# Expert rows fetched for 32 tokens times 4 experts, with the second table 42 beats behind the first

## The chip, the core and the metric

The kernel runs on one core of one Trainium2 chip. Times are device microseconds of one launch. The kernel before took 3191.5 us (median of 3 runs, 3190.24 to 3193.45). Engines: PE (matrix products), DVE (vector), ACT (activation functions), POOL (here it issues the gathers), SP (issues the other transfers). Each engine runs its own instruction list in order, and waits on semaphores that the others raise.

## The reference

Two sequences of 512 tokens, width 1024, float32, go through one encoder layer: a mixer (pooling branch and long-convolution branch) and then a block of retrieved experts, in which every token takes 8 heads x 16 = 128 experts out of 16384. Both outputs end in an RMS norm.

```
xn = rmsnorm(x);  h = x + mix(pool(xn), hyena(xn)) @ w_o
s = (rmsnorm(h) @ wq) . keys            # 8 heads, 2 x 128 scores
idx, gate = top 16 of 16 x 16 sums per head      # 128 experts per token
u_g = take(u_tab, idx);  v_g = take(v_tab, idx)  # rows of 1024 floats
act = gelu(sum_d u_g[t,e,d] xb[t,d]) * gate
out = h + sum_e act[t,e] v_g[t,e,:]
```

## The kernel before

**Tiles.** The 1024 tokens are 8 tiles of 128. Tiles 0, 1, 5, 6, 7 are *gathered* (`GATHERED`): for each of the 128 experts of a token its row of U and of V is fetched by an indirect DMA, 128 rows of 4 KB per fetch. Tiles 2, 3, 4 are *dense* (`DENSE`): they are multiplied with all 16384 rows of both tables, in 128 steps.

**Stages.** `first_sequence` runs the mixer and the scores of sequence 0. `second_and_experts` then does everything else in one block: the mixer of sequence 1 (class `Pre`, its units walked through by each engine), routing, the gathered tiles, the one-hot gates of the dense tiles ("chunks", L1535), and then the dense steps, each a *product* (U side, 8 matmuls, L1547) and, per four steps, six *jobs* (V side, 4 matmuls each, L1563).

**Beats.** The order of this block is written out by a counter `n`, the beat, that every engine's code runs through. U row n (of 640 = 5 tiles x 128 experts) is fetched at beat n by POOL (`fetch_u`, L1473), and DVE multiplies it with the tokens and sums it (`dot`, L1792). V row n is fetched at beat n + LAG (`fetch_v`, L1483), with LAG = 134. Four V rows make a *quad* on PE (`quad`, L1584): for each row a matmul with a diagonal matrix of that row's activations, added up in PSUM. The ring of U rows has 6 places and that of V rows 7; POOL waits before a fetch until the place is free, so a V fetch that waits also holds back the U fetches behind it.

**A U row before** holds, on partition t, the row of expert e of token t. A tile's activations are complete when all its 128 U rows have been multiplied. Then ACT applies the gelu, DVE the gates (`weigh`), PE turns the 128 x 128 result (`turn_act`) and DVE puts it on the diagonals (`set_diag`). This is why V has to stand more than 128 beats behind U.

**What else is tied to beats.** The units of sequence 1 are placed by `tick_of`: one tick (1.5 us of planned work) per beat up to LAG, then two ticks per beat up to beat 640, then one. They end at beat LAST = 248. The dense steps are spread evenly over the ticks from the last chunk (beat 279) to 16 ticks before the last beat: first product at beat 285, last job at beat 750 of 774. In PE's list the first product stands behind 152 V rows and the last job behind 616.

**Memory.** Some buffers of the mixer (`p.y`, `p.zt`, `p.kf0`, `p.kf`, `p.prods`) lie in the ring of V rows and in the diagonal buffer, which is free until V starts.

Of the kernel before, what the change touches and what calls it, by code (L numbers as in the profile page):

```python
# [22 lines left out]
P = 128  # L23
# [1189 lines left out]
def second_and_experts(nc, dram, R, small, handed, out):  # L1213

    NU, NV, NSC, NW, NO = 6, 7, 4, 3, 6
    Q, GJ = 4, 4
    ROWS = NG * P
    LAG = P + 6
# [13 lines left out]
    LAST = beat_of(probe / US, LAG, ROWS)  # L1232
    TURNED = beat_of(sum(Pre.span([u], ()) for u in units if u[0] not in ("q", "s")) / US, LAG, ROWS)
# [7 lines left out]
    assert 191 < LAST and LAST + 13 < 2 * P + GAP and LAST + 12 < P * 2 + 7 and LAST + 128 < 3 * P  # L1241
    CHUNK_AT = [GATED_AT[2] + 3 + 3 * c for c in range(EARLY // 2)]
# [20 lines left out]
    with ExitStack() as ctx:  # L1263
# [22 lines left out]
        gate_t, gate_n = [m.sb(f"gate_t{b}", [P, P]) for b in range(2)], [m.sb(f"gate_n{b}", [P, P]) for b in range(2)]  # L1286
# [7 lines left out]
        h, gain_f = place(56, D), place(60, D)  # L1294
# [9 lines left out]
        row_ps, tr_ps, act_ps = turn_ps[:, 0:P], turn_ps[:, P:512], turn_ps[:, P:2 * P]  # L1304
# [16 lines left out]
        p.y = v_all[:, 0:4].rearrange("p a (b c) -> p (a b) c", b=2)  # L1321
        p.zt = v_all[:, 4:6].rearrange("p a (b c) -> p (a b) c", b=2)
        p.kf0 = v_all[:, 6, 0:C]
        spare = diag[:].rearrange("p q c -> p (q c)")
        p.prods = [spare[:, b * L:(b + 1) * L] for b in range(4)]
        p.kf = [spare[:, (2 + b) * D:(3 + b) * D].rearrange("p (a c) -> p a c", a=2) for b in range(2)]
# [9 lines left out]
            "const_in", "xt_in", "acc_in", "h_in", "scored", "rows_done", "rows_turned", "rows_t_done", "steps", "steps_r0", "steps_r1", "dot_done"))  # L1336
        exp_done, gel_done, act_done, act_turned, diag_done, v_used, lead_done, gate_done = (m.sem(f"e_{n}") for n in (
# [8 lines left out]
        for n in range(CHUNK_AT[EARLY]):  # L1346
            while unit < len(units) and p.begin[units[unit]] <= tick_of(n, LAG, ROWS) * US:
# [17 lines left out]
        ADD_AT = [P * (g + 2) + 7 for g in range(NG)]  # L1365
        assert ADD_AT[-1] < END

        @block.sync
        def _(sp):
            def load_x(g):  # L1370
                tt = GATHERED[g]
                if g >= 2:
                    sp.wait_ge(dot_done, (g - 1) * P)
# [655 lines left out]
```

## Time and profile before

| | us |
|---|---|
| time shown, median of 3 | 3191.5 |
| the profiled execution's own time | 3190.53 |
| its span, first to last instruction | 3188.7 |
| first U fetch | 602.9 |
| first V fetch | 875.8 |
| first dense product, last dense product, last dense job (start) | 1502.7, 3087.0, 3128.1 |

A row of the view by stretch gives, for each engine, how long it was busy in that stretch, the share of full speed that was granted to PE's clock, the mean busy share of the 16 DMA engines and what they moved. "L1584" is line 1584 of the kernel. "A <- B: 16.6, 9, 4.3" in a list of waits says that A stood idle for 16.6 us in total, 9 times, 4.3 us at most, until B released it.

### The profile page before, as it was taken

What the parts mean: (1) busy time and instruction counts of PE and PEld (TensorE: products, weight loads), DVE (VectorE), ACT (ScalarE), POOL (GpSimd) and SP (SyncE); (2) the same over time, 40 slices, a digit from 0 to 9 for tenths busy, and PEclk for the clock granted to TensorE, in tenths of its full rate; (3) what the DMA queues carried; (4) which work ended last, traced back from release to release, by engine and by line L of the source; (5) the groups of instructions that cost most, each with busy time, mean ns of one, the idle gap of its engine ahead of it and who ended that gap; (6) DMA issues with size and microseconds to landing.
All of it is one profiled execution on the core that took longest, in us unless ns stands there. A gap on an engine that the chain in (4) does not pass through costs nothing.

```text
span 3188.7 us, 29076 instructions
## 1 busy us (share of the span) xinstructions
PE 2882.7 (90%) x10143; PEld 1442.5 (45%) x10143; DVE 1634.5 (51%) x3861; ACT 557.7 (17%) x1191; POOL 1552.4 (49%) x1335
## 2 busy tenths in 40 slices
PE   6999989757799979956899999999999999999995
PEld 4656647423334445533344444444444444443331
DVE  5331126797987646884555645555545344441111
ACT  4111123100115556663000000000000000000000
POOL 3112113356565536646665656555655555543343
PEclk9999999879899989977999999999999999999998
DMA  4332363498899999999999999999999999997886
GB/s 148 110 107 73 95 226 115 179 346 310 294 376 357 381 354 356 379 335 409 383 393 370 399 362 389 386 382 383 388 380 370 384 379 382 374 385 279 290 290 228
DMA packets 338537, 998.64 MB, mean 313 GB/s; under 512 B 31095, under 2 KB 109687, under 8 KB 335832
## 3 DMA queue, kind: packets, MB, share of 16 engines
q0 software_dynamic: 184320, 671.17, 55.4%
q1 hardware_dynamic: 152344, 300.45, 26.5%
q10 hardware_dynamic: 1728, 25.17, 1.9%
q8 instruction: 81, 1.33, 0.2%
q14 instruction: 64, 0.52, 0.0%
HBM read 950.26 MB, written 46.40 MB: 313 GB/s over the span
## 4 chain that ended last, share of the span: by engine, by line
PE 61%; DMA 8%; DVE 6%; POOL 3%; issue 2%; ACT 1%; SPq 0%; ACTq 0%; DVEq 0%; POOLq 0%
PE job_ps L1563 20%; PE wide_ps L1547 19%; PE v_ps L1584 9%; DMA v_rows<-in_peer_v,row_t 4%; PE job_ps L657 3%; PE wide_ps L657 2%; POOL u_row L1473 2%; PE gate_ps L657 2%; DVE u_row L1792 2%; DMA u_row<-in_peer_u,row_u 1%; PE wide_ps L1535 1%; DMA hand<-tmp_gates 1%; PE job_ps L635 1%; POOL v_rows L1483 1%; PE gate_ps L1535 1%
## 5 line engine op out<-in xcount | busy, mean ns | idle before, releaser
L1483 POOL DMA_INDIRECT v_rows<-in_peer_v,row_t x640 | 681.3, 1065 | 766.9 <-PE v_ps L1584 601.1
L1473 POOL DMA_INDIRECT u_row<-in_peer_u,row_u x640 | 749.6, 1171 | 365.1 <-DVE dots L1792 185.1
L1792 DVE CUSTOM_DVE_ANT_0 u_row<-u_row,x_tile 128x1024 f32<-128x1024 f32 x640 | 771.4, 1220 | 130.1 <-DMA u_row<-in_peer_u,row_u 127.6
L1547 PE MATMUL wide_ps<-hand,arena 128*128 128x384 f32 x2048 | 688.3, 490 | 0.0
L1563 PE MATMUL job_ps<-arena 128*128 128x512 f32 x1536 | 687.6, 596 | 0.0
L1547 PEld LDWEIGHTS wide_ps<-hand,arena 128*128 128x128 f32 x2048 | 385.0, 190 | 321.6 <-issue 83.5
L1563 PEld LDWEIGHTS job_ps<-arena 128*128 128x128 f32 x1536 | 287.5, 190 | 369.9 <-issue 340.9
L1584 PE MATMUL v_ps<-v_rows,diag 128*32 128x512 f32 x2560 | 373.6, 620 | 67.0 <-DMA v_rows<-in_peer_v,row_t 66.9
L1830 DVE TENSOR_TENSOR arena<-arena,job_ps 128x512 f32<-128x512 f32 x192 | 131.8, 686 | 492.8 <-PE job_ps L1563 492.6
L927 POOL TENSOR_TENSOR exact<-arena,exact 128x1024 fp32r<-128x1024 f32 x48 | 116.7, 2435 | 435.1 <-ACT exact L669 435.1
L1685 ACT ACTIVATE hand<-wide_ps 128x384 f32<-128x384 f32 x128 | 62.8, 490 | 1496.7 <-PE wide_ps L1547 1496.7
L1818 DVE TENSOR_TENSOR arena<-hand 128x384 f32<-128x384 f32 x128 | 71.2, 557 | 372.7 <-ACT hand L1685 355.4
L1584 PEld LDWEIGHTS v_ps<-v_rows,diag 128*32 128x32 f32 x2560 | 74.8, 111 | 313.7 <-issue 193.2
L99 PE MATMUL pre_ps<-exact 128*128 128x512 f32 x384 | 159.5, 415 | 2.1 <-DVE exact L817 2.1
L657 PE MATMUL wide_ps<-hand 128*128 128x512 f32 x288 | 136.6, 631 | 26.2 <-PEq L89 19.6
L100 PE MATMUL pre_ps<-exact 128*128 128x512 f32 x384 | 151.7, 395 | 0.0
L101 PE MATMUL pre_ps<-exact 128*128 128x512 f32 x384 | 151.3, 394 | 0.0
L657 PE MATMUL job_ps<-hand 128*128 128x512 f32 x320 | 141.2, 596 | 0.0
L1657 ACT ACTIVATE arena<-arena,gate_t,gate_n 128x128 f32<-128x128 f32 x320 | 127.4, 483 | 0.9
L657 PEld LDWEIGHTS wide_ps<-hand 128*128 128x128 f32 x288 | 57.6, 204 | 100.2 <-issue 96.7
L1649 ACT ACTIVATE arena<-iota,sel_t 128x128 f32<-128x128 f32 x320 | 97.5, 391 | 2.3 <-ACT arena L1672 2.3
L657 PEld LDWEIGHTS job_ps<-hand 128*128 128x128 f32 x320 | 60.3, 191 | 74.3 <-issue 74.3
(287 smaller groups left out, 2387.6 us busy)
## 6 DMA issues: line engine op xcount, KB each, us to landing
arena<-in_peer_ut SPq DMA_DIRECT2D x128, 512.0 KB, 9.7
arena<-in_peer_v SPq DMA_DIRECT2D x128, 512.0 KB, 9.3
hand<-tmp_gates SPq DMA_DIRECT2D x32, 768.0 KB, 22.3
tmp_gates<-arena ACTq DMA_DIRECT2D x10, 2048.0 KB, 10.9
arena<-in_w_in SPq DMA_DIRECT2D x32, 512.0 KB, 3.5
hand<-in_w_in SPq DMA_DIRECT2D x32, 512.0 KB, 6.8
u_row<-in_peer_u,row_u POOLq DMA_INDIRECT x640, 8.7
v_rows<-in_peer_v,row_t POOLq DMA_INDIRECT x640, 8.5
```

Source lines behind the costliest of these rows:

```text
L99: pe.matmul(out, w_lo, m_hi, start=first, stop=False)
L100: pe.matmul(out, w_hi, m_lo, start=False, stop=False)
L101: return pe.matmul(out, w_hi, m_hi, start=False, stop=last)
L657: return pe.matmul(out, self.w_raw[r][:, c], moving[0][:, k], start=first, stop=last)
L1473: pool.indirect_dma_start(u_row[n % NU][:], None, dram["peer_u"], bass.IndirectOffsetOnAxis(row_u[g % 2][:, e:e + 1], 0)).then_inc(u_in[n ...
L1483: pool.indirect_dma_start(v_row[n % NV], None, dram["peer_v"], bass.IndirectOffsetOnAxis(row_t[g % 3][:, t:t + 1], 0)).then_inc(v_in[n % N ...
L1547: last = pe.matmul(wide[j % 2][:, 0:TD], uw[j % NW][:, k * P:(k + 1) * P], x_t[:, k], start=k == 0, stop=k == KD - 1)
L1563: last = pe.matmul(job_ps[q % 2][:], actd[g % 2][:, jj, d * P:(d + 1) * P], vw[j % NO][:, half * 512:(half + 1) * 512], start=jj == 0, sto ...
L1584: last = pe.matmul(v_ps[half][32 * q:32 * q + 32, :], diag[:, q, 32 * c:32 * c + 32], v_row[r % NV][:, half * 512:(half + 1) * 512], start ...
L1657: last = act.activation(hot_b[c % 2][:, v], hot_b[c % 2][:, v], ACT.Relu, bias=gate_t[d % 2][:, t0 + v:t0 + v + 1], scale=gate_n[d % 2][:, ...
L1792: dve.tensor_tensor_reduce(out=u_row[n % NU][:], in0=u_row[n % NU][:], in1=xb[g % 2][:], scale=1.0, scalar=0.0, op0=ALU.mult, op1=ALU.add, ...
L1830: dve.tensor_tensor(part, part, job_ps[q % 2][:], ALU.add).then_inc(summed, 1)
```

## The change

- A U fetch now takes the rows of 4 experts of 32 tokens. Partition 32 j + u of fetch (quarter s, column c) holds expert 32 j + c of token 4 u + s. After 32 fetches a quarter of a tile (32 tokens, all experts) is complete, and gelu, gates, turn and diagonal are done per quarter: 20 times in place of 5, on 32 columns.
- LAG is 42 in place of 134. V rows are taken in the order of the quarters.
- The token tile that U rows are multiplied with is laid out per quarter, each token four times: 20 loads of four 32-partition pieces in place of 5 loads.
- The row numbers and the gates are rearranged for this by 16 small matmuls each (`by_quarter`), once per gathered tile; the U fetches of a tile wait for that.
- The units of sequence 1 are spread with a constant rate per beat after beat 42 (`now`), 1.57 ticks per beat, to the same last beat within one (247). The dense steps go from beat 284 to 659 of 682.
- The mixer buffers move from the V ring and the diagonals into the arena; the ring of score tiles has 2 places in place of 4; the tile of h has a place of its own and is loaded earlier.

In all, POOL's list now goes from U rows alone to U and V in turn 92 U rows earlier. Of POOL's list at the start of the block, before (`u_row`, `v_rows`: a fetch of U, of V; `diag`: the diagonals; the arena memset clears padding):

```order
L1486 MEMSET arena 128x528
L1473 DMA u_row<-in_peer_u,row_u 128x1024 x130
L1490 MEMSET diag 128x4096
L1473 DMA u_row<-in_peer_u,row_u 128x1024 x5
L1483 DMA v_rows<-in_peer_v,row_t 128x1024
```

and the same place now:

```order
L1501 MEMSET arena 128x528
L1502 MEMSET diag 128x4096
L1488 DMA u_row<-in_peer_u,row_u 128x1024 x43
L1498 DMA v_rows<-in_peer_v,row_t 128x1024
L1488 DMA u_row<-in_peer_u,row_u 128x1024
```

The first V fetch stands behind 43 U fetches in place of 135. At the other end, POOL's list closes with 43 V fetches in a row in place of 135.

Of PE's list, before, around the end of the inverse transform of sequence 1 (L594 the forward transform, L605 the inverse one, 32 matmuls, L657 the mixer's projections):

```order
L594 MATMUL gate_ps<-v_rows,arena 128x512 x4
L605 MATMUL wide_ps<-arena,v_rows 128x512 x2
L605 MATMUL job_ps<-arena,v_rows 128x512 x2
...
L657 MATMUL gate_ps<-hand 128x512 x8
L657 MATMUL wide_ps<-hand 128x512 x8
L611 MATMUL wide_ps<-arena,s_pool_w 128x512
```

and the same place now (L1531 the small matmuls of `by_quarter`, L1525 the turn of the row numbers, L1617 the quads; x8 is one quad of four V rows):

```order
L594 MATMUL job_ps<-arena 128x512 x4
L1617 MATMUL v_ps<-v_rows,diag 32x512 x8
L594 MATMUL job_ps<-arena 128x512 x4
L594 MATMUL gate_ps<-arena 128x512 x4
L605 MATMUL wide_ps<-arena 128x512 x2
L605 MATMUL job_ps<-arena 128x512 x2
...
L1531 MATMUL turn_ps<-row_f,s_ident 32x32 x16
L1525 MATMUL turn_ps<-s_ident,row_f 128x128
L1617 MATMUL v_ps<-v_rows,diag 32x512 x16
L1531 MATMUL turn_ps<-gate,s_ident 32x32 x16
```

Quads now stand between the units of the transform, where there were none, but not within the inverse one: two quads of it come together behind it.

Of PE's list, before, where the dense work ends (L1547 products, L1563 jobs, L1584 quads):

```order
L1547 MATMUL wide_ps<-hand,arena 128x384 x8
L1584 MATMUL v_ps<-v_rows,diag 32x512 x16
L1563 MATMUL job_ps<-arena 128x512 x4
L1584 MATMUL v_ps<-v_rows,diag 32x512 x8
...
L1584 MATMUL v_ps<-v_rows,diag 32x512 x48
```

and now (L1575 products, L1591 jobs, L1617 quads, L1602 the turn of a quarter's activations):

```order
L1575 MATMUL wide_ps<-hand,arena 128x384 x8
L1617 MATMUL v_ps<-v_rows,diag 32x512 x8
L1602 MATMUL turn_ps<-s_ident,act_e 32x32 x4
L1617 MATMUL v_ps<-v_rows,diag 32x512 x8
L1591 MATMUL job_ps<-arena 128x512 x8
...
L1617 MATMUL v_ps<-v_rows,diag 32x512 x48
```

The last job stands behind 616 V rows in both lists, six quads before the end. The first product stands behind 240 V rows now, in place of 152: 88 V rows have moved from the dense part of PE's list to the part ahead of it. Behind the first product PE's list now also has 4 x 16 + 12 x 4 = 112 small matmuls (L1531, L1602) in place of the last three 128-wide turns of activations.

The diff, cut to its core:

```diff
-    NU, NV, NSC, NW, NO = 6, 7, 4, 3, 6
+    NU, NV, NSC, NW, NO = 6, 7, 2, 3, 6
-    LAG = P + 6
+    QT = 32
+    LAG = QT + 10
...
+    LAST = 2 * P - 9
+    RATE = (probe / US - LAG) / (LAST - LAG)
+    now = lambda n: (min(n, LAG) + RATE * max(0, n - LAG)) * US
+    GEL_AT = [DOT_AT[QT * h + QT - 1] + 1 for h in range(4 * NG)]
+    X_AT = [DOT_AT[QT * (h - 1) + 4] if h >= 2 else 0 for h in range(4 * NG)]
+    ADD_AT = [P * (g + 1) + LAG + 1 for g in range(NG)]
...
-        p.y = v_all[:, 0:4].rearrange("p a (b c) -> p (a b) c", b=2)
-        p.zt = v_all[:, 4:6].rearrange("p a (b c) -> p (a b) c", b=2)
+        p.y, p.zt, p.kf0 = at(80, KD, L), at(40, LT, L), at(48, C)
...
+            def load_x(h):
+                tt = GATHERED[h // 4]
+                if h >= 2:
+                    sp.wait_ge(dot_done, (h - 1) * QT)
+                for j in range(4):
+                    sp.dma_start(xb[h % 2][QT * j:QT * (j + 1), :],
+                                 dram["xn2"][:, tt * D:(tt + 1) * D].rearrange("(u s) d -> s u d", s=4)[h % 4]
+                                 ).then_inc(x_in[h % 2], 16)
...
-                t = i % Q * 32 + i // Q
+                t = i % Q * 32 + i % QT // Q * 4 + i // QT
...
+            def by_quarter(out_ps, src):
+                for j in range(4):
+                    part = slice(QT * j, QT * (j + 1))
+                    for s_ in range(4):
+                        last = pe.matmul(out_ps[part, QT * s_:QT * (s_ + 1)], quarter[:, s_], src[:, part], start=True, stop=True)
+                return last
...
+            def turn_act(h):
+                s_ = h % 4
+                pe.wait_ge(act_done, h + 1)
+                turn_free()
+                for j in range(4):
+                    part = slice(QT * j, QT * (j + 1))
+                    last = pe.matmul(act_ps[part, :], act_e[:, QT * s_:QT * (s_ + 1)], ident[:, part], start=True, stop=True)
...
             def quad(n):
-                g, c = n // 32, n % 32
+                g, k = n // 32, n % 32
+                c = k % 8 * 4 + k // 8
+                if k % 8 == 0:
+                    pe.wait_ge(diag_done, n // 8 + 1)
...
             def turned_rows(g):
                 dve.wait_ge(rows_turned, g + 1)
+                dve.tensor_copy(row_u[g % 2][:], rowq_ps).then_inc(rows_u_done, 1)
```

## Rows read from the trace of the kernel before

**Rows 1.** The page: span, busy time by engine, and the 40 slices.

```profile
span 3188.7 us, 29076 instructions
PE 2882.7 (90%) x10143; PEld 1442.5 (45%) x10143; DVE 1634.5 (51%) x3861; ACT 557.7 (17%) x1191; POOL 1552.4 (49%) x1335
DMA  4332363498899999999999999999999999997886
GB/s 148 110 107 73 95 226 115 179 346 310 294 376 357 381 354 356 379 335 409 383 393 370 399 362 389 386 382 383 388 380 370 384 379 382 374 385 279 290 290 228
```

**Rows 2.** Busy time by stretch (busy us and count by engine).

```profile
core 0: us, PE busy (x) PEld busy (x) DVE busy (x) ACT busy (x) POOL busy (x), PEclk, DMA share, GB/s
0.00:603.00 603.00, 530.72 (x1894) 349.05 (x1895) 220.15 (x603) 132.86 (x187) 118.08 (x55) 0.95 0.37 119
603.00:876.00 273.00, 201.72 (x458) 88.75 (x457) 235.49 (x478) 20.85 (x31) 175.60 (x137) 0.88 0.90 320
876.00:1346.00 470.00, 440.77 (x1759) 219.04 (x1763) 328.48 (x936) 240.15 (x615) 263.84 (x229) 0.96 0.96 366
1346.00:1541.00 195.00, 118.72 (x583) 67.55 (x576) 132.87 (x330) 85.57 (x214) 108.68 (x93) 0.76 0.98 378
1541.00:2880.00 1339.00, 1331.26 (x4505) 619.81 (x4507) 674.97 (x1445) 66.54 (x126) 768.36 (x699) 1.00 1.00 381
2880.00:3118.00 238.00, 221.40 (x828) 90.28 (x820) 29.17 (x47) 10.92 (x18) 94.39 (x100) 0.97 0.82 288
3118.00:3188.70 70.70, 38.09 (x136) 8.04 (x128) 13.36 (x24) 0.81 (x4) 23.43 (x25) 0.87 0.61 216
```

**Rows 3.** Groups of PE, 1541 to 3118 us (busy, mean ns, idle before).

```profile
L1563 PE MATMUL job_ps<-arena 128*128 128x512 f32 x1520 | 680.2, 596 | 0.0
L1547 PE MATMUL wide_ps<-hand,arena 128*128 128x384 f32 x1996 | 670.2, 489 | 0.0
L1584 PE MATMUL v_ps<-v_rows,diag 128*32 128x512 f32 x1804 | 241.4, 605 | 24.3 <-DMA v_rows<-in_peer_v,row_t 24.2
```

**Rows 4.** Waits, 2880 to 3118 us (total us, times, longest).

```profile
PE v_ps L1584 <- DMA v_rows<-in_peer_v,row_t: 16.6, 9, 4.3
```

**Rows 5.** The page: DMA queue of the gathers (packets, MB, share of 16 engines).

```profile
q0 software_dynamic: 184320, 671.17, 55.4%
```

**Rows 6.** DMA totals of 603 to 876 us, then of 876 to 1346 us.

```profile
DMA packets 29564, 87.45 MB, mean 320 GB/s; under 512 B 2936, under 2 KB 7527, under 8 KB 29554
DMA packets 46582, 172.14 MB, mean 366 GB/s; under 512 B 4990, under 2 KB 8591, under 8 KB 45400
x_tile<-tmp_xn SPq DMA_DIRECT2D x1, 512.0 KB, 8.3
```

**Rows 7.** Busy time, 1440 to 1540 us alone.

```profile
1440.00:1540.00 100.00, 61.31 (x251) 29.07 (x251) 50.51 (x94) 26.51 (x65) 62.79 (x55) 0.74 1.03 406
```

**Rows 8.** Timeline, where the second half begins (start, us, engine, line).

```profile
592.27 8.98 PE L657 MATMUL wide_ps<-hand 128*128 128x512 f32 x16 [19.60 <-PEq L89]
602.90 1.09 POOL L1473 DMA_INDIRECT u_row<-in_peer_u,row_u  x1 [10.50 <-DVEq L1754]
```

**Rows 9.** Waits, 876 to 1346 us.

```profile
POOL v_rows L1483 <- PE v_ps L1584: 122.2, 21, 16.0
DVE u_row L1792 <- DMA u_row<-in_peer_u,row_u: 58.7, 21, 7.0
```

**Rows 10.** Groups of PE by line, 603 to 876 us: the inverse transform.

```profile
L605 PE MATMUL wide_ps<-arena,v_rows 128*128 128x512 f32 x32 | 16.9, 655 | 15.1 <-DVE diag L859 15.1
L605 PE MATMUL job_ps<-arena,v_rows 128*128 128x512 f32 x32 | 15.4, 604 | 0.0
```

**Rows 11.** The 128-wide turn, and weight loads of 32 columns (ns min/median/max).

```profile
L1510 PE MATMUL turn_ps<-s_ident,row_f x5: 272/301/333, 602.7 to 2319.9; 128*128 128x128 f32 x5
L1584 PEld LDWEIGHTS v_ps<-v_rows,diag x2560: 106/109/178, 887.8 to 3163.4; 128*32 128x32 f32 x197
```

**Rows 12.** Waits, 1541 to 2880 us.

```profile
PE v_ps L1584 <- DMA v_rows<-in_peer_v,row_t: 7.6, 5, 3.6
```

More of the change, by code:

```diff
@@ L1231, in second_and_experts @@
     probe = Pre.span(units, ())
-    LAST = beat_of(probe / US, LAG, ROWS)
-    TURNED = beat_of(sum(Pre.span([u], ()) for u in units if u[0] not in ("q", "s")) / US, LAG, ROWS)
+    LAST = 2 * P - 9
+    RATE = (probe / US - LAG) / (LAST - LAG)
+    now = lambda n: (min(n, LAG) + RATE * max(0, n - LAG)) * US
+    TURNED = next(n for n in range(ROWS) if now(n) >= sum(Pre.span([u], ()) for u in units if u[0] not in ("q", "s")))
     EARLY = CHUNKS // ND * 2
@@ L1241, in second_and_experts @@
     assert 191 < LAST and LAST + 13 < 2 * P + GAP and LAST + 12 < P * 2 + 7 and LAST + 128 < 3 * P
+    GEL_AT = [DOT_AT[QT * h + QT - 1] + 1 for h in range(4 * NG)]
+    X_AT = [DOT_AT[QT * (h - 1) + 4] if h >= 2 else 0 for h in range(4 * NG)]
+    ADD_AT = [P * (g + 1) + LAG + 1 for g in range(NG)]
+    NORM_AT = [max(ADD_AT[g] + 5, LAST + 5) for g in range(NG)]
+    assert TURNED + 4 < X_AT[8] and all(GEL_AT[h] + 4 <= LAG + QT * h + 3 for h in range(4 * NG))
+    for h in range(4 * NG):
+        assert not any(at + 2 <= GEL_AT[h] + 4 <= at + 4 for at in RANKED_AT)
+        assert not any(at + 1 <= GEL_AT[h] + 4 <= at + 3 for at in GATED_AT)
     CHUNK_AT = [GATED_AT[2] + 3 + 3 * c for c in range(EARLY // 2)]
@@ L1346, in second_and_experts @@
         for n in range(CHUNK_AT[EARLY]):
-            while unit < len(units) and p.begin[units[unit]] <= tick_of(n, LAG, ROWS) * US:
+            while unit < len(units) and p.begin[units[unit]] <= now(n):
                 kind, i = units[unit]
@@ L1414, in _ @@
             for n in range(END):
-                pre.upto(tick_of(n, LAG, ROWS) * US)
-                if n == TURNED + 4:
-                    for b in range(2):
-                        sp.wait_ge(p.n_out[b], 16 * sum(t % 2 == b for t in p.stored))
-                    load_x(2)
+                pre.upto(now(n))
+                for h_ in range(2, 4 * NG):
+                    if n == X_AT[h_]:
+                        if h_ == 8:
+                            for b in range(2):
+                                sp.wait_ge(p.n_out[b], 16 * sum(t % 2 == b for t in p.stored))
+                        load_x(h_)
+                if n == 60:
+                    load_h(0)
                 if n == LAST + 3:
@@ L1601, in _ @@
                             gates(c, u)
-                if n % P == 4 and P < n < ROWS + P:
-                    turn_act(n // P - 1)
+                for h_ in range(4 * NG):
+                    if n == GEL_AT[h_] + 4:
+                        turn_act(h_)
                 if n >= LAG + 3 and n < BEATS and (n - LAG) % Q == 3:
@@ L1719, in _ @@
                         hot_relu(c)
-                if n % P == 0 and P <= n <= ROWS:
-                    gelu(n // P - 1)
+                for h_ in range(4 * NG):
+                    if n == GEL_AT[h_]:
+                        gelu(h_)
                 for g in range(NG - 1):
@@ L1888, in _ @@
             for n in range(END):
-                while pre.at is not None and pre.at <= tick_of(n, LAG, ROWS) * US:
+                while pre.at is not None and pre.at <= now(n):
                     pre.step()
```

163 lines of the change are left out of this document (83 added, 80 removed).

## The prediction

> **What bounds the kernel now.** I read the page first: PE is busy for 90% of the span, and the DMA slices show nines almost throughout from the ninth slice on [rows 1]. Two resources are therefore near their limits, and an average cannot say which one sets the time where. The view by stretch does [rows 2]. The bounds are those of the program: first U fetch at 603 us, first V fetch at 876 us, end of sequence 1's mixer and scores (beat 248) at 1346 us, dense steps back to back from 1541 us, last U row at 2880 us, end of the dense jobs near 3118 us.
>
> From 603 to 1346 us (743 us) the reader is to see a DMA share of 0.90 and then 0.96, with DVE busy 235 of 273 us in the first part and PE 441 of 470 us in the second. From 1541 to 2880 us PE is busy 1331 of 1339 us at full clock. The DMA share is 1.00 there too, at 381 GB/s, but PE hardly ever waits for a V row: 7.6 us in 1339 [rows 12]. So this stretch is PE's. In the groups of PE by line [rows 3], products and jobs take 670.2 + 680.2 us of 1541 to 3118 us and the V rows 241.4 us. After 2880 us only V rows are fetched, PE waits 16.6 us for them [rows 4] and the DMA falls to 288 GB/s.
>
> **The change, part by part.** What moves is this: 88 V rows leave PE's list behind the first product (464 there before, 376 now) and stand ahead of it. Nothing of the gathers is saved; there are 640 + 640 fetches as before.
>
> *The stretch up to beat 248.* One fetch is 671.17 MB / 1280 = 0.524 MB [rows 5]. The stretch moved 87.45 + 172.14 = 259.6 MB [rows 6]. It gains 88 x 0.524 = 46.1 MB, and six more token tiles of 0.524 MB [rows 6], 3.1 MB (20 loads in place of 5 in the whole block, seven in place of one here). That makes 308.8 MB. PE's need rises from 201.7 + 440.8 = 642 us [rows 2] by 88 x 0.5, to some 690 us, and DVE's stays near 564 us. So PE, which nearly bound the second part, has room, and the DMA decides. Its rate is the uncertain number. The stretch itself ran at 259.6 MB / 743 us = 349 GB/s, its second part at 366; the next one, where U and V go in turn and PE is busy for only 61%, at 378; the dense one at 381 [rows 2]; and 1440 to 1540 us alone reached 406 [rows 7]. Hence 308.8 MB cost 885 us at 349 and 761 us at 406, which is +142 and +18 us on 743. I take 378, the row in which U and V alternate and PE is not the bound: 817 us, **+74 us**.
>
> 378 and not 406, because POOL issues in order and the V ring has 7 places. In 876 to 1346 us POOL stood 122.2 us in front of V fetches until PE released a place [rows 9], and a U fetch behind it stands too. The same can now happen in 92 more beats. The clearest place is the inverse transform, which has no quad in it: 16.9 + 15.4 us of matmuls and 15.1 us of waiting for DVE [rows 10], about 47 us. Seven rows of V and the U rows between them, some 7.3 MB, fill 19 us of it; for 28 us the gathers stand. The difference between 817 and 761 us is 56 us, so the value taken has room for this stall and as much again.
>
> *The Trainium skill* has a rule that speaks against the change harder still. The measured side first: 381 GB/s over 1339 us [rows 2] and 406 over 100 us [rows 7]. The page "DMA: Bandwidth & Descriptors", section "Where 436 GB/s comes from", says that transfers between HBM and SBUF are held by the HBM side, at about 358 GB/s for a core. By that the 308.8 MB would take 863 us, +120, and the whole would come out at 3268 us, which is inside the slow rival below. The rows are above that figure, so the sum does not go by it.
>
> *The dense part.* It loses 88 V rows on PE. Upper price: 241.4 us for 1804 / 4 = 451 rows, 0.535 us. Lower price: PE's busy time of 1331.3 + 221.4 us less products and jobs leaves 202.3 us, 0.449 us a row (the groups overlap in the pipeline) [rows 2, 3]. I take the middle, 0.49: **-43 us** (-40 to -47). PE also waited 24.2 us for V rows in 1541 to 3118 us [rows 3], 16.6 of them in the 238 us in which only V rows came [rows 4]. Before, about 110 V rows lay between the last U fetch and the last job; now the last U fetch stands at V row 598 and the last job at 616, so 18 do. I let 16.6 shrink to 2.7: **-14 us** (0 to -24). The 112 small matmuls of the quarters come on top. The trace shows none; bounds are a whole 128-wide turn each, 0.272 us, and a quarter of it, 0.068 [rows 11]: +30 and +8 us. I take 0.109, the load of 32 weight columns that each needs [rows 11]: **+12 us**. Together -45 (-63 to -10).
>
> *The beginning.* The first U fetch waits for 16 small matmuls, a turn and a copy in place of a cast: **+3 us** (0 to +10.5, POOL's whole wait there [rows 8]). PE puts that ahead of its first projection, which took 8.98 us while DVE was still busy with the row numbers [rows 8]; those 9 us are hidden as long as the DMA bounds the stretch, and cost 9 if it doesn't.
>
> *Costed at nothing.* The 20 gelus, weighings and diagonals: ACT is busy 557.7 us in all and DVE 675 of 1339 us in the dense stretch [rows 1, 2]; without that cover their chain, ten beats long, would hold up quads. The 2-place ring of scores: its loads now come one head ahead instead of three; if one is late, DVE and all dots behind it stand. The 1346 to 1541 us stretch: the same beats, the same rows, already at 378 GB/s. The end: the last job stands behind 616 V rows as before, so the 71 us after 3118 us stay. What is late next in the dense part is PE again: its DMA need falls while its products stay.
>
> Sum: 3 + 74 - 45 = **+32 us**. Against the profiled execution's own 3190.5 us (span 3188.7; it lies 1 us under the median shown) that is **3222 us**. All low ends together give -45, 3145 us; all high ends +142, 3332 us.
>
> **The rivals.** *The DMA fills up (faster).* If POOL never stands long, the stretch up to beat 248 runs like 1440 to 1540 us, at 406 GB/s: 761 us, +18. Then 3 + 18 - 45 = -24 us, 3166 us. For it: the 406 were reached with U and V in turn, and the work of sequence 1 is now spread more evenly. Against it: PE was busy 61% there, and would be near 690 of 761 us here. It decides from +42 us on, 785 us, that is 393 GB/s: above that rate the kernel is faster.
>
> *The dense part was bound by the DMA after all (faster).* Then its 46.1 MB less are worth 121 us at 381 GB/s: 3 + 74 - 121 = -44, 3146 us. Against it stands PE at 1331 of 1339 us.
>
> *The V ring stalls the U stream (slower still).* If the waits of [rows 9] spread over the new 92 beats, the stretch keeps its 349 to 366 GB/s: 844 to 885 us, +101 to +142, the whole 3249 to 3290 us, 3270 in the middle. For it: the inverse transform without a quad. Against it: part of the present 349 is due to a part in which only U rows came and DVE was the tight engine.
>
> That V does not come earlier can be left out: its first fetch stands behind 43 U fetches, and those need nothing of V.
>
> **How the numbers follow.** My forecast (372 to 392 GB/s, 3195 to 3240 us) gets 0.47, the filled DMA 0.22, the DMA-bound dense part 0.05, the stalled stream 0.20, and 0.06 lies between the forecast and the filled DMA, near no change. The range leaves out the outer parts of the rivals: 3165 to 3275 us. A measurement of this kernel can tell 0.2%, 6 us, from no change. Faster by more: 0.22 + 0.05, less a little that ends inside, 0.26. Within: 0.10. Slower: 0.64.
>
> **What would show it.** Right: the first V fetch near 700 us; beat 248 near 1420 us, with 370 to 390 GB/s up to there; from the first dense step to the last job some 45 us less than before, PE still above 98% busy; PE's waits for V rows in the dense part near 10 us; the end 71 us after. Wrong: beat 248 before 1390 us (the DMA filled up), a dense part shortened by 100 us (it was the DMA's), or long waits of POOL for V places in the first 134 beats (the slow rival).

## The result, and the profile after

The changed kernel takes **3227.0 us** (median of 4 runs, 3224.4 to 3229.2) against 3190.9 us of the kernel before on the same chip: a ratio of 1.0126, 95% interval 1.0108 to 1.0145. It is 36 us slower; the forecast was 32 us slower, 3222 us.

The page of the kernel after, the rows that answer to [rows 1] and [rows 5]:

```profile
span 3227.3 us, 30257 instructions
PE 2924.0 (91%) x10618; PEld 1463.0 (45%) x10618; DVE 1641.9 (51%) x3896; ACT 569.1 (18%) x1212; POOL 1539.8 (48%) x1335
DMA  4332362496999999999999999999999899999976
GB/s 147 113 102 72 110 228 93 168 378 254 397 396 400 389 367 335 393 384 360 412 342 382 375 340 381 352 343 368 342 389 355 337 372 360 348 374 366 355 282 215
q0 software_dynamic: 184320, 671.17, 54.6%
```

The gathers moved the same 671.17 MB. The tail of slices under nine is shorter than before, and a 6 stands in the tenth slice (726 to 807 us), where the gathers have run for some 120 us.

For a comparison by stretch both kernels are cut at the same four marks: first U fetch, U fetch of beat 247, first dense product, last U fetch. The view by stretch of the kernel before (columns as in [rows 2]):

```profile
603.00:1339.00 736.00, 635.49 (x2178) 303.41 (x2178) 557.12 (x1404) 255.91 (x633) 433.90 (x362) 0.93 0.93 349
1339.00:1503.00 164.00, 98.43 (x535) 60.39 (x534) 123.95 (x311) 89.18 (x223) 94.24 (x80) 0.76 0.97 375
603.00:1503.00 900.00, 733.91 (x2711) 363.80 (x2711) 681.07 (x1715) 345.09 (x855) 528.14 (x441) 0.90 0.94 354
```

and of the kernel after:

```profile
609.00:1452.00 843.00, 734.13 (x2735) 330.81 (x2734) 569.50 (x1432) 267.53 (x649) 517.03 (x452) 0.94 0.96 367
1452.00:1587.00 135.00, 89.83 (x566) 56.70 (x564) 110.42 (x289) 85.91 (x217) 77.07 (x67) 0.82 1.00 382
609.00:1587.00 978.00, 823.97 (x3299) 387.51 (x3297) 679.92 (x1719) 353.44 (x865) 594.10 (x519) 0.92 0.97 369
1587.00:3100.00 1513.00, 1486.27 (x5098) 699.21 (x5097) 712.10 (x1528) 78.91 (x152) 781.97 (x719) 0.99 0.97 361
3100.00:3168.00 68.00, 63.63 (x224) 24.99 (x226) 13.81 (x24) 2.98 (x5) 26.40 (x27) 0.95 0.70 248
```

The way from the first U fetch to the first product is 78 us longer (978 for 900), at 369 GB/s in place of 354. From the first product to the last job (3128 us before, 3167 us after) it is 1580 us in place of 1625, 45 less. The last U row is fetched at 2850 us in the trace of the kernel before (2849.8, not the 2880 of the prediction; none of its terms changes by it). From there to the last job, where only V rows come, it was 278 us and is now 68.

Groups of PE from the first product to the last job, before (1503 to 3128 us):

```profile
L1584 PE MATMUL v_ps<-v_rows,diag 128*32 128x512 f32 x1856 | 254.0, 608 | 35.0 <-DMA v_rows<-in_peer_v,row_t 34.9
```

and after (1587 to 3167 us), answering to [rows 3]:

```profile
L1575 PE MATMUL wide_ps<-hand,arena 128*128 128x384 f32 x2048 | 688.6, 490 | 0.0
L1591 PE MATMUL job_ps<-arena 128*128 128x512 f32 x1535 | 687.4, 596 | 0.8 <-DMA arena<-in_peer_v 0.8
L1617 PE MATMUL v_ps<-v_rows,diag 128*32 128x512 f32 x1506 | 204.8, 612 | 30.3 <-DMA v_rows<-in_peer_v,row_t 30.3
L1602 PE MATMUL turn_ps<-s_ident,act_e 128*32 128x32 f32 x96 | 3.2, 206 | 0.0
L1531 PE MATMUL turn_ps<-gate,s_ident 128*32 128x32 f32 x64 | 2.9, 227 | 0.0
L1531 PE MATMUL turn_ps<-row_f,s_ident 128*32 128x32 f32 x64 | 2.9, 227 | 0.0
```

A V row is four records, so 464 V rows were multiplied here before and 376 are now. PE still waits 30.3 us for V rows (34.9 before), and the small matmuls cost 9.0 us. Of these waits 25.9 us now fall in the part where U rows still come and 4.4 behind it; before it was 18.3 and 16.6.

The hole that the prediction named is there. Three views of the kernel after, first POOL's timeline (start, duration, and in brackets what it waited for):

```profile
736.14 0.94 POOL L1488 DMA_INDIRECT u_row<-in_peer_u,row_u  x1 [0.30 <-issue]
769.62 1.51 POOL L1498 DMA_INDIRECT v_rows<-in_peer_v,row_t  x1 [32.54 <-PE v_ps L1617]
```

then PE's:

```profile
736.46 3.65 PE L605 MATMUL wide_ps<-arena 128*128 128x512 f32 x4 [3.93 <-DVE arena L859]
...
763.98 1.88 PE L605 MATMUL job_ps<-arena 128*128 128x512 f32 x4
765.79 1.47 PE L1531 MATMUL turn_ps<-row_f,s_ident 128*32 128x32 f32 x32
767.19 0.33 PE L1525 MATMUL turn_ps<-s_ident,row_f 128*128 128x128 f32 x1
767.45 2.78 PE L1617 MATMUL v_ps<-v_rows,diag 128*32 128x512 f32 x22
```

then the view by stretch, two slices of 20 us of it and one well behind it:

```profile
740.00:760.00 20.00, 20.00 (x48) 8.88 (x47) 0.90 (x2) 0.00 (x0) 0.00 (x0) 1.00 0.33 119
760.00:780.00 20.00, 15.19 (x113) 6.53 (x111) 4.70 (x11) 0.00 (x0) 8.24 (x8) 0.91 0.37 121
880.00:900.00 20.00, 19.14 (x55) 7.51 (x54) 9.64 (x17) 5.03 (x6) 15.54 (x15) 1.00 1.03 409
```

PE works through the inverse transform from 736 to 766 us. POOL issues nothing for 32.5 us, and the DMA drops to 119 GB/s between neighbours near 400. DVE stands there too, and this is the doubt that the experiments had to settle:

```profile
DVE row_u L1797 <- PE turn_ps L1525: 26.7, 1, 26.7
```

It waits for the turn of tile 1's row numbers, which stands behind the same transform in PE's list. Two waits, either of which could empty the DMA, end within 2 us of each other.

### The profile page after: what moved, and what is told of

The parts are those of the page before. It is cut to its first block, busy times and chain, and to the rows that moved or that the text cites. A ratio compares the mean times of both kernels' runs of the same rounds, so it can differ in the third digit from the quotient of the medians.

```text
span 3227.3 us, 30257 instructions
## 1 busy us (share of the span) xinstructions
PE 2924.0 (91%) x10618; PEld 1463.0 (45%) x10618; DVE 1641.9 (51%) x3896; ACT 569.1 (18%) x1212; POOL 1539.8 (48%) x1335
## 3 DMA queue, kind: packets, MB, share of 16 engines
q0 software_dynamic: 184320, 671.17, 54.6%
q8 instruction: 85, 1.39, 0.2%
## 4 chain that ended last, share of the span: by engine, by line
PE 59%; DMA 10%; POOL 5%; DVE 4%; issue 3%; ACT 1%; SPq 0%; ACTq 0%; DVEq 0%; POOLq 0%
PE job_ps L1591 20%; PE wide_ps L1575 20%; PE v_ps L1617 8%; DMA v_rows<-in_peer_v,row_t 6%; POOL u_row L1488 3%; PE job_ps L657 2%; POOL v_rows L1498 2%; PE wide_ps L657 2%; PE gate_ps L657 1%; DMA u_row<-in_peer_u,row_u 1%; DVE u_row L1831 1%; PE wide_ps L1563 1%; DMA hand<-tmp_gates 1%; DMA hand<-in_w_o 1%; DMA tmp_gates<-arena 1%
## 5 line engine op out<-in xcount | busy, mean ns | idle before, releaser
L1498 POOL DMA_INDIRECT v_rows<-in_peer_v,row_t x640 | 706.2, 1103 | 795.6 <-PE v_ps L1617 634.2
L1488 POOL DMA_INDIRECT u_row<-in_peer_u,row_u x640 | 712.2, 1113 | 386.0 <-DVE dots L1831 199.9
L1591 PE MATMUL job_ps<-arena 128*128 128x512 f32 x1536 | 687.8, 596 | 0.8 <-DMA arena<-in_peer_v 0.8
L1575 PE MATMUL wide_ps<-hand,arena 128*128 128x384 f32 x2048 | 688.6, 490 | 0.0
L1575 PEld LDWEIGHTS wide_ps<-hand,arena 128*128 128x128 f32 x2048 | 385.3, 190 | 317.9 <-issue 80.0
L1617 PE MATMUL v_ps<-v_rows,diag 128*32 128x512 f32 x2560 | 393.6, 626 | 77.2 <-DMA v_rows<-in_peer_v,row_t 77.2
L1591 PEld LDWEIGHTS job_ps<-arena 128*128 128x128 f32 x1536 | 288.3, 190 | 363.0 <-issue 331.0
L1617 PEld LDWEIGHTS v_ps<-v_rows,diag 128*32 128x32 f32 x2560 | 79.3, 112 | 333.9 <-issue 189.6
L657 PE MATMUL wide_ps<-hand 128*128 128x512 f32 x320 | 142.9, 601 | 0.0
L657 PE MATMUL job_ps<-hand 128*128 128x512 f32 x288 | 131.1, 610 | 2.1 <-ACT hand L718 2.1
L1693 ACT ACTIVATE arena<-arena,gate_t,s_pool_w 128x128 f32<-128x128 f32 x320 | 127.4, 482 | 1.0
L657 PEld LDWEIGHTS wide_ps<-hand 128*128 128x128 f32 x320 | 60.7, 193 | 78.8 <-issue 78.8
L657 PEld LDWEIGHTS job_ps<-hand 128*128 128x128 f32 x288 | 55.1, 195 | 72.7 <-issue 70.3
```

The source lines that it names most:

```text
L657: return pe.matmul(out, self.w_raw[r][:, c], moving[0][:, k], start=first, stop=last)
L1488: pool.indirect_dma_start(u_row[n % NU][:], None, dram["peer_u"], bass.IndirectOffsetOnAxis(row_u[g % 2][:, e:e + 1], 0)).then_inc(u_in[n ...
L1498: pool.indirect_dma_start(v_row[n % NV], None, dram["peer_v"], bass.IndirectOffsetOnAxis(row_t[g % 3][:, t:t + 1], 0)).then_inc(v_in[n % N ...
L1575: last = pe.matmul(wide[j % 2][:, 0:TD], uw[j % NW][:, k * P:(k + 1) * P], x_t[:, k], start=k == 0, stop=k == KD - 1)
L1591: last = pe.matmul(job_ps[q % 2][:], actd[g % 2][:, jj, d * P:(d + 1) * P], vw[j % NO][:, half * 512:(half + 1) * 512], start=jj == 0, sto ...
L1617: last = pe.matmul(v_ps[half][32 * q:32 * q + 32, :], diag[:, q, 32 * c:32 * c + 32], v_row[r % NV][:, half * 512:(half + 1) * 512], start ...
```

## The experiments

Theory: ahead of the first product the DMA is the bound, so 88 V rows cost their bytes there plus the hole at the inverse transform; behind it PE is the bound, and they are worth what PE spent on them. Rivals: the hole is DVE's, not the V ring's; the new layout itself costs the time; the dense part hangs on the DMA.

| kernel | us | ratio to before, 95% interval |
|---|---|---|
| after | 3227.0 | 1.0126, 1.0108 to 1.0145 |
| e1, quads inside the transform | 3203.5 | 1.0056, 1.0037 to 1.0074 |
| e2, LAG 66 | 3211.2 | 1.0067, 1.0045 to 1.0089 |
| e3, LAG 134 | 3254.3 | 1.0206, 1.0171 to 1.0242 |
| e4, 64-row V fetches | 3283.2 | 1.0308, 1.0269 to 1.0346 |
| e5, LAG 124 | 3243.5 | 1.0173, 1.0139 to 1.0208 |
| e6, half the V matmuls | 3152.6 | 0.9900, 0.9870 to 0.9931 |
| e7, e1 with beat 235 as the last | 3217.8 | 1.0092, 1.0065 to 1.0119 |
| e8, after with tile 1 ranked later | 3230.6 | 1.0146, 1.0119 to 1.0173 |
| e9, LAG 124, tile 1 ranked later | 3237.6 | 1.0163, 1.0138 to 1.0189 |
| e10, e1 with narrow token tiles | 3185.1 | 0.9993, 0.9977 to 1.0009 |
| e11, e1 with LAG 66 | 3189.3 | 1.0009, 0.9993 to 1.0025 |
| e12, e11 with quads ahead of chunks | 3194.0 | 1.0021, 1.0010 to 1.0033 |

The kernel before took 3188.1 to 3190.9 us (medians) in the runs beside these; the ratios are to that, and differences of medians below carry up to 3 us of it. Stretches are read from one profiled execution of each kernel, which lies up to 6 us from its median (e2 and e11: 6 above), so differences of stretches can be off by some 5 us.

**e1: quads inside the inverse transform.** PE's unit yields between its eight steps, so that what is due in other work goes in between.

```diff
                 for e, k in enumerate(DFT_ORDER):
+                    if self.ready and e:
+                        yield self.begin[kind, n] + self.COST["i"] * e / 8
```

> The changed kernel with quads let into the inverse transform on PE (nothing else moved). Theory (the stretch up to beat 248 is the DMA's, and one stall at the inverse transform empties it): POOL's 32.5 us in front of a V fetch near 737 us shrink below 10, the 28 us of transfer lost in 740 to 780 us come back, the whole goes from 3227 to 3200-3208 us. Rival 1 (only the bytes count, the queue catches up a stall later): 3222-3227 us. Rival 2 (the stall is one of many small ones in the V ring): at most 10 us, 3217 us or more.

3203.5 us, as the theory had it, 23.5 less than the kernel after. Its view by stretch, up to beat 247 and in the slice that was empty:

```profile
609.00:1429.00 820.00, 722.94 (x2735) 328.78 (x2734) 569.16 (x1430) 267.20 (x649) 512.69 (x452) 0.95 0.99 378
760.00:780.00 20.00, 20.00 (x87) 8.83 (x86) 10.34 (x19) 0.23 (x1) 14.71 (x15) 1.00 1.03 410
```

The slice that ran at 121 GB/s runs at 410, and the stretch at 378 with a share of 0.99. But e1 brings the turn of the row numbers forward as well, so it does not say which of the two waits was the cause.

**e8: the turn of tile 1's row numbers behind the transform.** The experts of tile 1 are chosen nine beats later (`RANKED_AT`). Quads stay outside as in the kernel after; DVE comes to that turn only when PE is done.

```diff
-    RANKED_AT = (2, 51, 149, ...
-    GATED_AT = (8, 58, 152, ...
+    RANKED_AT = (2, 60, 149, ...
+    GATED_AT = (8, 69, 152, ...
```

> The kernel after, with the ranking of tile 1 nine beats later (RANKED_AT 60, GATED_AT 69), so that DVE is not standing at the turn of the row numbers (26.7 us in the kernel after) while PE works through the inverse transform; the quads stay outside of it. Two waits end together in the kernel after, POOL's 32.5 us for a V place and DVE's 26.7 us for the turn. Theory, as predicted: the V ring alone opens the hole; POOL stands 30 us or more again, the time stays at 3222 to 3230. Rival: DVE's wait opens it (dots stop, the U ring stays full); without it the time falls by the 20 to 25 us that quads inside the transform gave, to 3202 to 3210.

3230.6 us: nothing is won. Waits of e8 in 725 to 790 us:

```profile
DVE u_row L1831 <- DMA u_row<-in_peer_u,row_u: 38.0, 6, 29.3
POOL v_rows L1498 <- PE v_ps L1617: 32.6, 2, 31.9
```

DVE no longer waits for PE. It now waits 29.3 us for a U row instead, because POOL, which would fetch it, stands 31.9 us in front of a V row. The two slices of 740 to 780 us run at 156 and 132 GB/s. So the V ring is enough to open the hole, as the prediction had it; DVE's wait in the kernel after lay in its shadow. Whether DVE's wait would be enough as well, e5 and e2 show.

**e5 and e9: V nearly as far behind as before.** The new layout with LAG = 124, and the same with tile 1 ranked later.

```diff
-    LAG = QT + 10
+    LAG = 124
```

> The changed kernel with V 124 beats behind U: the new layout with V late again, but ten beats sooner than in the run at 134, so that a quarter's diagonal place is free before it is written. Theory (the dense part of the run at 134 was 1681 us because DVE stood 92 us in front of the diagonals; the layout itself costs some 8 us ahead of the dense part and 10 in it): first fetch to first product 914 us, dense part 1630, whole 3205-3215 us, no wait of DVE for the diagonals. Rival (the layout is what slows the dense part): dense part 1670 us or more, whole 3245-3255 us.

> LAG = 124 and the same later ranking. No V row is fetched near the inverse transform, so the hole that the trace of LAG = 124 alone shows there (201 and 75 GB/s in two stretches of 20 us, DVE 26.7 us at the gates' turn) can come from DVE's wait alone. Theory: it does, and the new layout costs about 25 us less without it: 3243.5 - 22 = 3221. Rival: the layout's cost is its bytes (9.0 MB more up to beat 247, 24 us at 378 GB/s) and small matmuls, the hole is made good later; then 3238 to 3246.

3243.5 and 3237.6 us: both are slower than the kernel after. What I expected of e5 was missed by 28 us (it came out just under its rival's range, with a dense part of 1645 us); e9 came out at the lower end of its rival's range. So the new layout without the early V rows costs 47 to 55 us, of which the prediction had only the 23 of its small terms (3 of the first fetch, 8 of the 3.1 MB, 12 of small matmuls); the ten beats by which V is still nearer than before are in it too.

One more thing differs: LAG also sets the pace of sequence 1's units. To end at the same beat they go at 1.57 ticks per beat behind beat 42, but at some 1.65 behind 66 and 1.95 behind 124 (worked out from the same sum of ticks). What that alone does was not tried.

The hole at the transform is there in e5 without any V row near it. DVE's wait is its cause there, for a turn that stands behind the transform (now that of the gates), and POOL stands 26.3 us in front of a U fetch until DVE goes on:

```profile
DVE gate_q L1836 <- PE turn_ps L1531: 26.7, 1, 26.7
```

```profile
740.00:760.00 20.00, 20.00 (x43) 8.78 (x44) 4.20 (x8) 0.00 (x0) 3.55 (x3) 0.91 0.60 201
760.00:780.00 20.00, 14.93 (x68) 7.10 (x67) 8.24 (x15) 0.23 (x1) 6.16 (x5) 0.86 0.28 75
```

e9 was to take this wait away and did not. With tile 1 later, the turn of the gates leaves the transform and that of the row numbers comes into it, and DVE stands for that one instead:

```profile
DVE row_u L1797 <- PE turn_ps L1525: 23.4, 1, 23.4
```

In e9 the same slices run at 235 and 148 GB/s, and the time falls by 6 us with overlapping intervals. So e9 does not tell what the hole costs at this distance, nor that its rival's reason is the right one. Up to beat 247 the DMA of e5 has gaps in which it could be made good later:

```profile
612.00:1375.00 763.00, 666.12 (x2388) 315.65 (x2386) 561.73 (x1421) 264.56 (x638) 433.94 (x370) 0.93 0.94 348
```

**e3: the new layout at the old distance.** The same line with LAG = 134.

> The changed kernel with V 134 beats behind U, as before the change: the new layout of U rows alone (token tiles loaded four times, small matmuls, quarters), without the earlier V. Theory: the kernel before + 8 us (3.1 MB more token tiles up to beat 248) + 10 (112 small matmuls of 0.09 us in the dense part) + 6 (first U fetch later) = 3209-3215 us. Rival 2 (the layout is the whole cost): 3225-3230 us. A third way, that the layout costs nothing: 3188-3194 us.

3254.3 us, 42 above the middle of what I expected. Up to the first product it needs 908 us, 8 more than the kernel before, although it has a hole too (75 GB/s in 740 to 760 us); that speaks for a hole being made good where the DMA has gaps, and is no proof of it. DVE's waits in its dense part show one reason for the rest:

```profile
DVE diag L1850 <- PE v_ps L1617: 64.1, 10, 10.3
```

The diagonals have four quarter places. At this distance a new quarter must wait until the quads of the quarter four back are done, and the dots stand behind it. This distance is no clean control, which is why e5 was run.

**e2 and e11: LAG = 66,** without and with e1's edit.

```diff
-    LAG = QT + 10
+    LAG = 66
```

> The changed kernel with V 66 beats behind U in place of 42, so that the first V fetch stands after the inverse transform. Theory: the stall goes (-28), 24 V rows fewer stand ahead of the dense part (-24 x 1.38 us of transfer = -33, +24 x 0.49 = +12 on PE in the dense part, +4 for the longer end): 3227 - 45 = 3182 us, under the kernel before. Rival 1 (bytes alone): -33 + 16 = 3210 us. Rival 2 (the new layout itself is what costs): no change, 3220-3230 us.

> Quads inside the inverse transform and LAG = 66: 24 V rows less ahead of the first product than at 42. Theory, from 78 rows between LAG 124 and 42: ahead of the product a row costs 0.45 us, in the dense part 0.55 with PE, so the distance matters little once the hole is gone: 3203.5 + 2 = 3205. Rival: V rows cost what their bytes cost, 1.39 us ahead of the product: 24 x (1.39 - 0.55) = 20 us less, 3183, which would be faster than the kernel before.

3211.2 and 3189.3 us. e2 came out where the first rival of its expectation had it: the hole did not go. Its first V fetch stands at 743.6 us, inside the transform, and no V fetch waits for a place there; DVE waits for the turn of the gates, and POOL for DVE in front of a U fetch (735 to 800 us):

```profile
POOL u_row L1488 <- DVE dots L1831: 28.0, 2, 24.9
DVE gate_q L1836 <- PE turn_ps L1531: 27.8, 1, 27.8
```

So either wait is enough: e8 takes DVE's wait for PE away and the V ring keeps the hole, e2 takes the V ring's away and DVE keeps it. What they share is PE's 30 us without a break, and the edit that breaks it helps in both places: 22 us from e2 to e11, 23.5 from the kernel after to e1. e11 is 14 us faster than e1, between the two numbers expected (2 slower, 20 faster), and as fast as the kernel before.

For the price of a V row, e5 and e2 differ by the line of LAG alone, and both have DVE's hole; e11 and e1 differ by the same line, and have none. From the first U fetch to the first product, in this order (e5, e2, e11, e1):

```profile
612.00:1534.00 922.00, 763.50 (x2978) 377.15 (x2976) 680.53 (x1725) 356.85 (x867) 517.08 (x444) 0.91 0.94 351
610.00:1568.00 958.00, 805.27 (x3202) 386.15 (x3201) 679.77 (x1720) 354.93 (x866) 558.48 (x495) 0.92 0.96 364
609.00:1544.00 935.00, 799.47 (x3204) 384.20 (x3203) 680.06 (x1718) 354.90 (x866) 575.85 (x495) 0.93 0.98 373
609.00:1566.00 957.00, 812.04 (x3300) 382.94 (x3299) 679.31 (x1718) 353.05 (x865) 591.70 (x519) 0.93 0.99 378
```

and the V rows of PE behind it, in the same order:

```profile
L1617 PE MATMUL v_ps<-v_rows,diag 128*32 128x512 f32 x1825 | 259.9, 614 | 35.8 <-DMA v_rows<-in_peer_v,row_t 35.8
L1617 PE MATMUL v_ps<-v_rows,diag 128*32 128x512 f32 x1602 | 217.0, 609 | 27.8 <-DMA v_rows<-in_peer_v,row_t 27.6
L1619 PE MATMUL v_ps<-v_rows,diag 128*32 128x512 f32 x1600 | 215.0, 609 | 29.4 <-DMA v_rows<-in_peer_v,row_t 29.4
L1619 PE MATMUL v_ps<-v_rows,diag 128*32 128x512 f32 x1504 | 202.1, 610 | 30.8 <-DMA v_rows<-in_peer_v,row_t 30.8
```

By records, 56 V rows go ahead of the product from e5 to e2, and 24 from e11 to e1. The 56 cost 36 us there, 0.64 each, under half of the 1.39 of their bytes, since they fill DMA time that stood empty (351 to 364 GB/s); the 24 cost 22 us, 0.92 each, since less is left to fill (373 to 378). What they give back in the dense part (1645 to 1587 us, 1589 to 1576) is 58 us, 1.04 each, and 13 us, 0.54 each. So of the three distances 66 is the best, with the hole (3243.5, 3211.2, 3227.0 us) as without it (3189.3 and 3203.5). Distances between them were not tried.

**e6: half of the V matmuls in the dense part.** V rows from 256 on are multiplied for the first 512 columns alone; all their bytes are still fetched.

```diff
                 for half in range(2):
+                        if half and n >= 64:
+                            continue
...
-                        if half:
+                        if half or n >= 64:
                             last.then_inc(v_used, 1)
```

> The changed kernel in which the V rows from 256 on are multiplied for the first 512 columns alone (the second half of those sums is left out); every fetch stays. Theory (the dense part is PE's, 0.49 us a V row): 360 rows x 0.245 = -88 us, 3139 us. Rival (the dense part is the DMA's): 3215-3227 us.

3152.6 us, 74 less than the kernel after, of 88 expected. The dense part takes 1508 us in place of 1580, and its row shows PE at 1474 of them beside a DMA share of 0.99:

```profile
1585.00:3093.00 1508.00, 1474.34 (x4594) 699.71 (x4594) 724.82 (x1552) 81.80 (x157) 838.25 (x742) 0.99 0.99 372
```

With PE's V work down from 204.8 to 128.7 us, 72 us of the 76 come off. The dense part is PE's in the main; e10 shows what the bytes have in it.

**e10: narrow token tiles.** e1, with 64 of 1024 columns loaded from the third piece on.

```diff
-                    sp.dma_start(xb[h % 2][QT * j:QT * (j + 1), :],
+                    w = D if h < 2 else 64
+                    sp.dma_start(xb[h % 2][QT * j:QT * (j + 1), 0:w],
```

> Quads inside the inverse transform, and the token tile's pieces from the third on are loaded with 64 of 1024 columns: the same number of loads and waits, 8.8 MB less in the block, 2.5 of them before beat 247 (the sums are those of old tokens in the other columns). Theory (the stretch up to the first product is bound by bytes, the dense part by PE): 2.5 MB at 378 GB/s, 7 us less than 3203.5, 3197. Rival (bytes do not bind even with the quads inside): within 3 us of 3203.5. If the dense part still hung on bytes as well: 8.8 MB, 23 us less, 3180.

3185.1 us, 18.4 less than e1, where the theory had 7 and the third way, bytes in the dense part too, 23. To the first product 948 us in place of 957: 9, near the 7. The other 10 us come off the dense part (1576 to 1566 us), where PE's waits for V rows fall from 30.8 to 23.0 us:

```profile
L1620 PE MATMUL v_ps<-v_rows,diag 128*32 128x512 f32 x1505 | 198.8, 609 | 23.0 <-DMA v_rows<-in_peer_v,row_t 23.0
```

PE's work is the bound there, but its waits for V rows follow the bytes.

**e4: the first 88 V fetches with 64 of 128 rows,** to take the bytes alone away (the places of V are cleared once at the start).

```diff
+                hp = P // 2 if n < 88 else P
-                pool.indirect_dma_start(v_row[n % NV][], ...
+                pool.indirect_dma_start(v_row[n % NV][0:hp], ...
```

> The changed kernel in which the first 88 V fetches take 64 rows in place of 128 (half of the sums of tile 0 are left out); PE, POOL and the order are the same. Theory (DMA-bound ahead of the dense part): 88 x 0.262 = 23.1 MB less at 378 GB/s, -61 us, 3166 us; at least -40. Rival (V ring and PE's order set the pace, not the bytes): 0 to -15, 3212 us or more.

3283.2 us: 56 more in place of 61 less. The DMA was as busy as can be and moved far less. Two stretches of e4 with such fetches:

```profile
700.00:735.00 35.00, 26.43 (x81) 10.10 (x80) 15.78 (x30) 0.00 (x0) 12.80 (x12) 0.95 0.98 265
790.00:1040.00 250.00, 210.55 (x606) 72.99 (x604) 124.89 (x261) 18.61 (x26) 148.70 (x137) 0.90 1.03 262
```

At the same share of 1.03 the kernel after moves 409 GB/s (880 to 900 us, above). The experiment says nothing about the price of the bytes; it found something else (last section).

**e7: the first product sooner.** e1, with the units of sequence 1 ending at beat 235 and the chunks 2.5 beats apart; the first product at beat 272 in place of 284.

```diff
-    LAST = 2 * P - 9
+    LAST = 235
-    CHUNK_AT = [GATED_AT[2] + 3 + 3 * c for ...
+    CHUNK_AT = [GATED_AT[2] + 3 + 5 * c // 2 for ...
```

> The kernel with quads inside the inverse transform, and sequence 1 finished at beat 235 in place of 247, chunks 2.5 beats apart in place of 3, so that the first dense product stands at beat 272 in place of 284. Theory (ahead of the dense part the DMA is the bound and PE has room, in the dense part PE is the bound and the DMA has room): 24 fetches of 0.524 MB move into the dense part, 12.6 MB / 385 GB/s = -33 us ahead of it, +6 us for 12 V rows on PE in it: 3203 - 27 = 3176 us, under the kernel before. Rival (with the stall gone PE bounds the first part): 3193-3203 us.

3217.8 us, 14 slower than e1, where 27 less were expected. The first product comes 958 us after the first U fetch (957 in e1), although 12 beats fewer lie between, and the dense part grows to 1587 us. Fewer beats did not make the stretch shorter. In 1300 to 1400 us its DMA runs at 300 and 327 GB/s (two slices of 50 us), where e1 has 372 and 383; why was not followed further.

**e12: quads ahead of chunks.** e11, with each quad before the chunk of gates of its beat.

> LAG = 66, quads inside the inverse transform, and in PE's list every quad put ahead of the chunk of gates of its beat. In the kernel with the first two alone POOL stands 123.8 us for V places in 604 to 1430 us; the longest wait, 19.6 us, ends at a quad that stands behind a selection's turn and a chunk, for which PE itself stood 3.9 us, and others of 7 to 10 us end at quads behind chunks too. Theory (these are holes of the same kind as at the inverse transform, each some 8 us of DMA): POOL's waits fall below 100 us and the time to about 3178, 11 us less than 3189.3 and faster than the kernel before. Rival (the ring refills what short waits leave, or the chunks become late by what the quads win): 3185 to 3195, no change.

3194.0 us, ratio 1.0021 against e11's 1.0009: not faster, as its rival had it. POOL's waits for V places in 604 to 1430 us fall from 123.8 to 108.2 us:

```profile
POOL v_rows L1500 <- PE v_ps L1619: 108.2, 31, 11.8
```

Shortening the longest wait from 19.6 to 11.8 us and the sum by 15.6 brought nothing that shows, where breaking the one of 32 us, in which both rings run empty, brought 23.5. What the remaining 108 us cost is not shown.

## Why the prediction was right, point by point

By the marks of the two profiled executions: first U fetch 603 to 609 us, +6 (forecast +3); to the first product 900 to 978, **+78** (forecast +74); to the last job 1625 to 1580, **-45** (forecast -45); behind it 61 to 60. Together +38, the difference of the spans (3227.3 - 3188.7); the medians differ by 36.

**The stretch up to beat 248: bytes right, rate and end wrong.** 367 GB/s x 843 us are 309.4 MB; the forecast had 308.8. But the rate was 367 and not 378, below the 370 to 390 given as the sign, and beat 247 came at 1452 us, not near 1420. The step that failed is "the value taken has room for this stall and as much again". It had none: with the hole filled (e1) the stretch ran at exactly 378 GB/s, 820 us, and the forecast was 817. The hole came on top: 23 us here, forecast as 28 us of standing, and 23.5 us of the whole time. On this stretch the slow rival was right (844 us at its lower end, 843 measured), with its own mechanism: POOL's waits for V places (202.2 us from 600 us to the first product, 155.6 before), and the inverse transform without a quad. The prediction saw the V ring there but not that DVE's waits for PE's new turns end behind the same transform (26.7 us in the kernel after, 27.8 in e2); its sum has no term for them.

**What made up for it: "the same beats, the same rows" was wrong too.** From beat 247 to the first product it took 135 us, not 164. The rows above give 164 x 375 = 61.5 MB before and 135 x 382 = 51.6 MB after; 9.9 MB less are 26 us of the 29 at 378 GB/s. POOL was further behind with the U stream when PE came to its first product: 29 + 38 fetches of U and V were issued between these marks, 37 + 43 before. So part of the +107 up to beat 247 (843 against 736) had only moved across the mark. Cut at the first product, the two errors, +33 and -29 us against the forecast, nearly cancel. That the sum came within 5 us is luck to that extent.

**The price of a V row ahead of the product** was right in size. The forecast charged 88 rows their bytes at 378 GB/s, 122 us, and took 56 us off because the old 259.6 MB would go at 378 in place of 349: 66 us net, 0.75 a row. Measured are 0.64 for 56 rows and 0.92 for 24: 58 us for these 80, of which the forecast made 60.

The chain before, e5, e2, e11, e1, after splits the measured +78 into 22 + 36 - 23 + 22 + 21 (900, 922, 958, 935, 957, 978 us): the layout with DVE's hole and 8 V rows, 56 rows, that hole filled, 24 rows, the hole of the kernel after. Apart from the 80 rows that is 20 us, where the forecast had 14 (8 of bytes and the other 8 rows).

The same chain splits the -45 of the dense part into +20 - 58 + 2 - 13 + 4. The +20 is mostly PE's own work: from the first product to the last job PE is busy 1607.4 us in e5 and 1590.0 before. Small matmuls grew by 9.0 us, V rows by 6 (259.9 against 254.0, for 8 rows fewer), products and jobs by 5. So the layout cost more in the dense part than the 12 of the forecast, and the rows gave back more. Why a V row costs PE more at this distance, and how much of the 22 us is the hole, is not shown.

**The dense part.** V rows: 254.0 to 204.8 us, -49 (forecast -43, range -40 to -47). PE's waits for V rows: 34.9 to 30.3 us, -5 (forecast -14, to near 10 us): behind the last U fetch they shrank as forecast, from 16.6 to 4.4 us, but where U rows still come they grew from 18.3 to 25.9. Small matmuls 3.2 + 2.9 + 2.9 = 9.0 us (forecast 12). The sum is -45, exact only because the three errors (-6, +9, -3) cancel. That PE is the bound is shown by e6, and PE stayed at 98% (1486 of 1513 us).

**The rivals.** The DMA did not fill up: 367 GB/s, 378 with the hole filled, 393 would have been needed. The dense part was not the DMA's, though e10 shows it a little of both. The slow rival held for its stretch; behind it, 29 us came back.

*The Trainium skill,* "DMA: Bandwidth & Descriptors", section "Where 436 GB/s comes from", would have had this stretch at about 358 GB/s at best. The rows disagree: 378 GB/s over 820 us in e1. The same page of the Trainium skill says, under "Measured (HBM→SBUF, 128 partitions, SWDGE, issued from GpSimd)", that a core gets about 358 GB/s when both cores of its HBM domain stream. The prediction left that condition out; this kernel runs on one core.

**A better version.** No run with all the work in it beats both kernels. e11 beats the kernel after by 38 us and equals the kernel before (0.9993 to 1.0025).

## What to carry to other kernels

Before transfers are moved from a stretch that a compute engine bounds into one in which the DMA is nearly full, measure the gaps in the second: here the first rows that filled them cost under half of their bytes (0.64 of 1.39 us), the next ones two thirds (0.92), and the best of three distances lay in the middle. Where one queue issues two streams in order, find the longest piece of another engine's work without a break, and everything that waits behind it: here 30 us of PE held the places of the V ring and the turns that DVE needed, either was enough to stop both streams, and with one of them taken away the hole stayed. Breaking the piece won 22 to 23.5 us, where the whole loss was 36. Compare stretches between marks of the engine that sets the end, since a mark on a queue that runs ahead shifts with its lead.

## What the hardware showed that was not expected

Gathers of 64 rows of 4 KB ran the DMA at 262 to 265 GB/s with a share of 0.98 to 1.03 (e4), while gathers of 128 rows ran at 409 GB/s with a share of 1.03 (the kernel after, 880 to 900 us). The queue of the gathers (packets, MB, share of 16 engines) in 790 to 1040 us of e4:

```profile
q0 software_dynamic: 15061, 52.91, 85.0%
```

and in 603 to 876 us of the kernel before:

```profile
q0 software_dynamic: 19173, 69.83, 70.9%
```

A packet of e4 took 0.226 us (85.0% of 16 x 250 us, by 15061), one of the kernel before 0.162 us (70.9% of 16 x 273 us, by 19173). These are means over the 64-row fetches of V and the 128-row ones of U between them. Halving the partitions of a fetch did not halve its cost, and the whole became slower. The runs do not show why.

Sixteen small matmuls of 32 x 32 (32 records) took 1.47 us, 0.092 us each, between the 0.068 and 0.272 us that bounded them.
